# The second merge's gate products run three ahead of its branch products, in four PSUM banks, with new order tables

### What does this kernel compute?

```python
h = x + 0.5 * swiglu_1(rmsnorm(x))                # d_ff 2816
u = rmsnorm(h)
hg_q, hg_f, hg_i, hg_og, att, gate_A, gate_B = split(u @ w_in)
y_A = hgrn2(hg_q, hg_f, hg_i, hg_og)              # 4 heads, gated linear recurrence in chunks
y_B = dilated_attention(att)                      # 3 groups x 8 heads, combined by softmax denominators
merged = sigmoid(gate_A) * (y_A @ w_A) + sigmoid(gate_B) * (y_B @ w_B)
h = h + merged @ w_out
h = h + 0.5 * swiglu_2(rmsnorm(h))
out = rmsnorm(h) * gain
```

### What was edited?

It has three parts. First, the second merge's TensorE stream: gate n now goes to bank 0, 1, 4 or 5 by n % 4, and the branch product n follows after gate n + 3, so that four gate products stand ahead of the first branch product; at the end three branch products follow with no gate between. Banks 4 and 5 are those of the attention scores, so gates 2 and 3 wait for the last score's reader (`abi`). Second, a few waits are added for the buffers that this sharing touches. Third, all five order tables are new; they contain the same steps in another order, in all stages. No arithmetic is added or removed.

```diff
 ORDER_PE = """          (the start, the end of attention, and what follows; the rest is likewise another order)
-a9 f5 a7 f10 a4 f7 a4 f2 a4 f7 a4 f247 b f2 b f5 b f4 b f6 b f b f4 p2 b p2 b p4 s2 v2 q v4 ...
+a8 f a2 f a f3 a f a f a f2 a2 f8 a2 f3 a f a f a4 f3 a f a4 f5 a f a2 f248 b2 f7 b f b f6 b f b f5 p2 b2 p6 v2 s2 v4
...
-... q u3 q u q4 u3 A3 u A3 u2 A3 u2 A7 u4 A11 u A5 u A u2 A25 u2 B96 w21 c w c w24 c w2 c w4 g4 w4 c2 w6 g4 c
-w2 g3 c g240 d2 g5 d g3 d g12 d2 g3 d g3 d5 g3 d6
+... q u3 q4 u q u A u A2 u A2 u2 A2 u2 A3 u A3 u3 A16 u A14 u3 A13 u2 B96
+w17 c w5 c w18 c w c g w2 g w4 c w5 g w c w g w6 g2 w2 g w g w g2 c g c g237 d g3 d g8 d2 g9 d g d g5 d3 g d g d g2 d
+g d2 g d4
 ORDER_POOL = """
-l10 a2 l4 a6 F3 f F6 f F5 h3 f F2 h5 F3 b21 o b3 o2 p2 s6 ...
+l6 a l a l2 a l3 a l a l a4 F3 f F9 f F2 h F3 h f h F2 h2 b h2 b14 h b4 l b4 o b p2 o s5 ...
...
+    def gate_bank(n):
+        return (0, 1, 4, 5)[n % 4]
...
         def merge_b():
             pe.wait_ge(s["mAm"], 32)
-            for n in range(32):
...
-                if n >= 2:
-                    pe.wait_ge(s["mBt"], n - 1)
-                for kc in range(8):
-                    i = h.matmul(banks[n % 2][:], ...)
...
+            for step in range(35):
+                if step < 32:
+                    n = step
...
+                    if n >= 4:
+                        pe.wait_ge(s["mBt"], n - 3)
+                    elif n >= 2:
+                        pe.wait_ge(s["abi"], 2 * len(score_no))
+                    for kc in range(8):
+                        i = h.matmul(banks[gate_bank(n)][:], ...)
...
+                if step >= 3:
+                    n = step - 3
...
+                    if n >= 2:
+                        pe.wait_ge(s["mBs"], n - 1)
+                    else:
+                        pe.wait_ge(s["aev"], 144)
+                    pe.wait_ge(s["fy"], 24 + 2 * tt + 2)
+                    for c in range(4):
+                        i = h.matmul(banks[2 + n % 2][:], lhsT=w[:, (8 + c) * 128:(9 + c) * 128], rhs=yatt[c][:, tsl(tt)], ...)
...
         def out_proj():
...
                 if n >= 2:
                     pe.wait_ge(s["resw"], n - 1)
+                else:
+                    pe.wait_ge(s["mBt"], 32)
...
         def ffn(f):                      # ScalarE
+            if f:
+                act.wait_ge(s["mBm"], 32)
...
         def merge_b():                   # ScalarE
...
-                h.activation(out=sA[n % 2][:], in_=banks[n % 2][:], func=AF.Tanh, scale=0.5).then_inc(s["mBt"], 1)
+                h.activation(out=sA[n % 2][:], in_=banks[gate_bank(n)][:], func=AF.Tanh, scale=0.5).then_inc(s["mBt"], 1)
...
         def norm2():                     # ScalarE
+                    if n == 0:
+                        act.wait_ge(s["mBb"], 32)
...
         def ffn(f):                      # VectorE
+                if f and j == 6:
+                    dve.wait_ge(s["add2"], 24)
```

More of the change, by code:

```diff
@@ L30 @@
 ORDER_PE = """
[L31 to L40, removed]
@@ L41 @@
-w2 g3 c g240 d2 g5 d g3 d g12 d2 g3 d g3 d5 g3 d6
+a8 f a2 f a f3 a f a f a f2 a2 f8 a2 f3 a f a f a4 f3 a f a4 f5 a f a2 f248 b2 f7 b f b f6 b f b f5 p2 b2 p6 v2 s2 v4
+p v2 p s v2 q s4 q p s v2 q2 s2 p q s2 v2 q p s3 q2 s v2 p q s q s p v s v p q2 s4 v2 q s p v2 s2 p v s q s v s p q
+s2 p v2 s q p2 s2 q2 s p v2 s q s3 p q s v2 q2 p s2 q2 p s u s q2 p s p s2 u v s q2 v u p s2 q2 p s q s u p v s v s u
+s p v q s v p2 s u s q v2 s p q v p s4 v u s p2 v s v q2 p s p u v2 u p2 s q p q s v s2 v s p q2 p2 q u q s p q2 p u
@@ new lines @@
+s q s v s2 q v s3 q2 p2 u2 s q2 p2 s2 u q v s2 v q s3 v s v u p s2 p v s u p s2 v s p s q v s v q u p s2 p v s v u s
+p s q s2 p s u q v2 s2 p2 u s2 q p s3 p s q v2 q s2 q u2 s q2 v s q2 u2 s3 q2 s u2 q2 v s2 q2 s u q s4 q u s u q2 u
+q6 u q4 u3 q2 A2 u q A u2 A q A2 q2 u q3 u A2 u q2 A3 u q u q2 A u q u q2 u q4 A u q A q u q3 A2 q4 u2 A q u3 q2 A q
+u q2 u2 q A q2 u2 q3 A u q3 u2 q3 u q2 u q3 u A u2 q2 A q u q2 u3 q A q u A q3 u2 q2 u A2 u q2 u2 q u q u q3 A u2 q2
+u2 q6 u q4 u3 A q4 u q2 u2 q3 A q4 u q2 A u2 q u q2 u2 q2 u2 q3 u2 q3 u2 q A q u A q2 u2 q2 u2 q3 u q u q2 u2 q4 u q3
@@ L42 @@
+u3 q4 u A u2 q2 A q u q3 u2 q3 u2 q6 u2 q2 u2 A q3 u2 q2 u2 q3 u A u q u q8 u q2 u q2 u q u2 q3 u3 q2 u q A q A q u2
+q u q3 u q2 A u3 q2 u q5 u q u A u q2 u q2 u q u3 q4 u q u A u A2 u A2 u2 A2 u2 A3 u A3 u3 A16 u A14 u3 A13 u2 B96
+w17 c w5 c w18 c w c g w2 g w4 c w5 g w c w g w6 g2 w2 g w g w g2 c g c g237 d g3 d g8 d2 g9 d g d g5 d3 g d g d g2 d
+g d2 g d4
 """
 ORDER_ACT = """
-a12 f3 a4 f a4 f2 a2 f a2 f21 02 f60 b38 p4 b2 p7 v2 p3 v p4 v3 s q s2 v3 q p3 v s q v2 s2 q v2 q v p4 v2 s p s p2 s
@@ L45 @@
[L45 to L49, removed]
@@ L50 @@
-q u2 q t4 q u2 q u2 t4 u2 q2 u2 t2 u2 q t q t q t2 q3 t q u q u2 q u t q3 u2 q A q A u2 A q2 u2 q u2 q u q u q u2 q
-u2 q u2 q u2 q u2 q2 u A u2 A u3 A u2 A t3 A t u2 A5 u4 A u A u A7 t5 B2 t7 B30 c28 g2 c8 g2 c2 g c g2 c g81 d50
+a12 f3 a2 f a5 f a f a4 f53 0 f18 0 f11 b38 p4 b2 p7 v2 p2 v p4 v3 s p s q s v2 p q v p2 v q v2 s2 q s v2 p v q p3 v
+q p2 s p v s2 v p4 q s p3 s2 v q p v2 p3 q v3 s q p s p2 s v q v2 q p4 q u s u p2 s p s q v3 u q p4 v u s p3 s2 v q
+p4 v q u p2 s p s2 p4 v3 q p u p2 v3 p4 q v p3 s u q p3 q p s2 v q v u q p3 v s q p4 s2 v q v u2 v p s p s2 p v u2 p4
@@ new lines @@
+q v u s p2 s2 p u q p4 v u v s v s2 p3 v u q v p2 v p s p s q s v3 q p u2 q u p u p q s u2 q s2 q v u q v u s q s v s
+u q u2 q u q4 u t u t2 u2 A q u q u t A q u2 q u A t2 u t q t q t2 u t u q t q A u q u t q t q t u t A u q4 A q u3 q
+u q3 u q u2 A q u q u q2 u4 q2 u q u2 A q u q u3 q u q u2 q u2 q u t u q t u q u t2 q u q t u q A q t u2 q t q u t u
+t q2 u t3 q2 u q t3 q u t u q u q u q u q u A q u q u2 q2 A u q u2 q u2 q2 u2 q u2 q u q u q2 u3 q2 u q u3 q2 u2 q t
+q t u2 t q t q u q t u2 t u t q u t q u t2 u q u q t4 q2 t u2 q2 A u q t u q2 u2 q u2 q3 u q u2 q u q u q A q u q u2
@@ L52 @@
+q u2 q u2 q u q u3 q2 A u3 A u2 A u3 A t3 A2 u A t A2 u A u A2 u2 A2 t A u t A2 u A u A t6 B2 t4 B30 c29 g c g c5 g
+c2 g c g c2 g83 d50
 """
 ORDER_DVE = """
-02 a2 x8 a2 x8 f a f2 a f a x6 a x2 f3 x8 f147 p f2 p2 f8 y2 f y3 f4 y3 f4 y3 f3 y5 f4 y f y2 f2 y f y s y3 p4 y p y7
-p s3 p4 v s3 v s p2 s5 v s2 p2 s2 p o v s2 o v s7 p5 s5 v s4 p5 s3 v s2 p2 s p2 s3 v s2 p v s3 u s u s3 p u p3 s p s
-v u s3 u s4 p4 u2 s p s u2 s7 p4 u p v s5 u2 p4 v u p s3 v s u p4 u p u p s2 v s3 p2 s4 p2 u2 p s2 v s3 p2 s4 p u2 p
@@ L57 @@
[L57 to L60, removed]
+0 a2 x7 a2 x3 f x5 f2 a x a f a x5 a x3 f2 x3 f x f x4 f44 0 f103 p f12 y3 f3 y f y2 p y f y3 f2 y f2 p f y3 f y2 f y
@@ new lines @@
+f y2 f2 y f y f y3 p4 y2 p y6 p s4 p4 v s4 v p2 s p s4 v p s2 p s2 o v o s3 v s4 p s p4 s9 p v p s p3 s5 v s4 p2 v p3
+s5 v s3 u s u p5 u s4 u s u v s2 u s p3 s p u p u s2 u s3 p s p s2 p2 s p v u s2 p3 v p2 s3 u2 s2 v s2 p5 u2 p s3 v
+s2 p s2 p s2 p2 u4 p s3 v s2 p s3 p s p u2 p s5 u s u s2 p s p3 u p v s5 u s2 u s p u p v p2 s p s4 u s3 u2 v p2 s p
+s4 v u s u p u s2 p u5 s5 u s3 u5 v u s2 u7 t u A u2 t u2 A u4 A u t u3 t u2 t u t2 u A u A t u7 A u15 A u22 A u4 t
+u5 A u3 t3 u t u3 t u t2 u17 A u33 t u4 t A u5 t u3 t3 u3 t u A t u25 A u13 A u2 A u6 A u3 A4 u2 A2 u A u A t A2 u A
@@ L61 @@
+u3 A2 t u A3 u2 t4 B2 t B2 t B56 w5 B w B w4 B w3 z w z2 w2 z2 w2 z w z w z2 w B z2 w3 z w z4 w3 z g z w z2 w g z g
+w2 z g2 z3 g z3 g z3 g z g156 k2 g k g k g2 k2 g k2 g3 k4 g4 k g2 k3 g4 k2 g k2 g k g k g k2 g2 k g k3 g3 k12
 """
 ORDER_POOL = """
-l10 a2 l4 a6 F3 f F6 f F5 h3 f F2 h5 F3 b21 o b3 o2 p2 s6 o p s3 p s4 p o s4 o p s4 p s4 p s4 p o p s4 p o s4 p o s4
-p s4 p s4 p s4 o s3 p s o s3 A2 o2 A o10 A o13 A3 B2 A w B2 w B4 G3 c24 G3 g G4 g G8 g G4 d22
+l6 a l a l2 a l3 a l a4 F3 f F9 f F2 h F3 h f h F2 h2 b h2 b14 h b4 l b4 o b p2 o s5 o s p s3 p s2 o s2 p s4 p s4 p
@@ L65 @@
+s2 o s2 p s o s2 p2 s4 o p s4 o p s4 p s5 o p s3 p s8 p o2 s4 A2 o9 A o14 A o2 A4 B4 w B4 w c4 G2 c7 G c13 G5 g G4 g
+G9 g G d22
 """
 ORDER_SP = """
-0 y2 o2 y2 o10 w4 k10
+0 y4 o12 w4 k10
 """
@@ L609, in merge_b @@
             pe.wait_ge(s["mAm"], 32)
-            for n in range(32):
-                dm, tt = n // 4, n % 4
-                w = wmB[dm % 4]
-                pe.wait_ge(s["wmB%d" % (dm % 4)], 16 * (dm // 4 + 1))
-                if n >= 2:
-                    pe.wait_ge(s["mBt"], n - 1)
-                for kc in range(8):
[L617 to L630, removed]
+            for step in range(35):
+                if step < 32:
+                    n = step
+                    dm, tt = n // 4, n % 4
+                    w = wmB[dm % 4]
+                    pe.wait_ge(s["wmB%d" % (dm % 4)], 16 * (dm // 4 + 1))
+                    if n >= 4:
[3 more added lines that the diff above has]
+                    for kc in range(8):
+                        i = h.matmul(banks[gate_bank(n)][:], lhsT=w[:, kc * 128:(kc + 1) * 128], rhs=xnT[:, kc, tsl(tt)], start=kc == 0, stop=kc == 7)
+                        if kc == 7:
```

(12 more changed lines are left out.)

### What does the profiler show before the change?

The page is one execution under the profiler, slowest core; times in us unless marked ns, Lnnn a source line. Parts: engine busy times, 40 slices in busy tenths (PEclk is TensorE's granted clock), DMA queues, the critical chain, the costliest instruction groups (busy, mean ns, idle before and its releaser), DMA issues.

```text
span 1681.0 us, 26531 instructions; the slowest of 8 cores (1677.8 to 1681.0 us)
## 1 busy us (share of the span) xinstructions
PE 1624.1 (97%) x9318; PEld 798.4 (47%) x9318; DVE 752.5 (45%) x1227; ACT 596.6 (35%) x1016; POOL 226.4 (13%) x321
## 2 busy tenths in 40 slices
PE   5999999999989999899999999999999999999997
PEld 2444444444434545456566664344444444444444
DVE  4414213312475575764456565454631421331237
ACT  3310110011345666666575754423431011001133
POOL 3100100010341221210000000102420010001023
PEclk9999999999989999999999999999999999999999
DMA  8430141291052000022222213553034032105105
GB/s 242 61 59 13 28 79 26 39 150 25 1 164 75 14 14 14 8 45 48 38 37 45 36 27 48 103 155 88 1 49 71 13 54 49 30 1 88 26 0 201
DMA packets 29600, 95.22 MB, mean 57 GB/s; under 512 B 3232, under 2 KB 5408, under 8 KB 26912
## 3 DMA queue, kind: packets, MB, share of 16 engines
q0 software_dynamic: 23472, 65.19, 22.9%
q1 hardware_dynamic: 6000, 28.34, 4.7%
HBM read 133.52 MB, written 16.78 MB: 89 GB/s over the span
## 4 chain that ended last, share of the span: by engine, by line
PE 92%; ACT 3%; DVE 2%; issue 2%; DMA 1%; POOL 1%; DVEq 0%; ACTq 0%; POOLq 0%
PE bank L360 18%; PE bank L348 18%; PE bank L387 18%; PE bank L511 9%; PE bank L525 5%; PE bank L410 4%; PE bank L596 3%; PE bank L642 3%; PE bank L617 3%; PE bank L580 2%; PE bank L439 2%; PE bank L628 2%; PE bank L604 2%; PE bank L561 1%; DMA s_hT<-xT 1%
## 5 line engine op out<-in xcount | busy, mean ns | idle before, releaser
L348 PE MATMUL bank<-s_xnT,s_wgu 128*128 128x512 bf16 x1408 | 334.2, 380 | 0.2 <-DMA s_wgu<-wgu 0.2
L360 PE MATMUL bank<-s_xnT,s_wgu 128*128 128x512 bf16 x1408 | 332.6, 379 | 0.1
L993 DVE TENSOR_TENSOR s_actT<-s_sg,bank 128x512 bf16<-128x512 f32 x176 | 120.7, 688 | 452.2 <-PE bank L360 443.6
L708 ACT ACTIVATE s_sg<-bank 128x512 f32<-128x512 f32 x176 | 104.8, 597 | 603.9 <-PE bank L348 603.8
L387 PE MATMUL bank<-s_actT,s_wd 128*128 128x512 bf16 (+1 forms) x1472 | 307.1, 370 | 0.3 <-DVE s_hT L1015 0.2
L387 PEld LDWEIGHTS bank<-s_actT,s_wd 128*128 128x128 bf16 x1472 | 143.8, 98 | 161.2 <-issue 1.2
L348 PEld LDWEIGHTS bank<-s_xnT,s_wgu 128*128 128x128 bf16 x1408 | 137.9, 98 | 166.9 <-issue 1.5
L360 PEld LDWEIGHTS bank<-s_xnT,s_wgu 128*128 128x128 bf16 x1408 | 137.7, 98 | 166.4 <-issue 0.6
L1015 DVE SCALAR_TENSOR_TENSOR s_hT<-bank,s_hT 128x512 f32<-128x512 f32 (+1 forms) x200 | 132.8, 670 | 141.7 <-PE bank L387 141.6
L511 PE MATMUL bank<-s_xnT,s_watt 128*128 128x512 bf16 x768 | 181.5, 379 | 2.1 <-ACT s_qR L817 1.2
L1147 DVE TENSOR_TENSOR s_tmp<-bank,s_bias 128x512 f32<-128x512 f32 (+1 forms) x200 | 101.1, 550 | 58.0 <-PE bank L561 47.2
(11 more groups left out here) (142 smaller groups left out, 1412.0 us busy)
## 6 DMA issues: line engine op xcount, KB each, us to landing
s_wgu<-wgu POOLq DMA_DIRECT2D x44, 512.0 KB, 6.4
s_wd<-wd POOLq DMA_DIRECT2D x44, 256.0 KB, 11.7
s_watt<-watt POOLq DMA_DIRECT2D x36, 256.0 KB, 3.6
hsp<-s_hT SPq DMA_DIRECT2D x4, 2048.0 KB, 9.8
s_hT<-hsp SPq DMA_DIRECT2D x4, 2048.0 KB, 10.4
s_hT<-xT POOLq DMA_DIRECT2D x6, 1024.0 KB, 22.0
outT<-s_hT SPq DMA_DIRECT2D x6, 1024.0 KB, 3.9
s_whg<-whg POOLq DMA_DIRECT2D x8, 512.0 KB, 14.2
```

What stands on the lines that cost most here:

```text
L348: i = h.matmul(banks[gb][:], lhsT=w[:, kc * 128:(kc + 1) * 128], rhs=xnT[:, kc, tsl(tt)], start=kc == 0, stop=kc == 7)
L360: i = h.matmul(banks[ub][:], lhsT=w[:, (8 + kc) * 128:(9 + kc) * 128], rhs=xnT[:, kc, tsl(tt)], start=kc == 0, stop=kc == 7)
L708: h.activation(out=sg[f][n % 2][:], in_=banks[n % 2][:], func=AF.Silu).then_inc(s["silu%d" % f], 1)
L993: h.tensor_tensor(out=actT[f][:, j - FFN_GROUPS[gi][0], tsl(tt)], in0=sg[f][n % 2][:], in1=banks[2 + n % 2][:], op=ALU.mult).then_inc(s["h ...
```

### How fast was the old version?

| what | before |
|---|---|
| time, median of 3 runs | 1682.45 us (1682.43 to 1683.06) |
| profiled execution, its own time | 1682.53 us |
| span of the slowest core in it | 1681.0 us (all cores 1677.8 to 1681.0) |
| mean granted TensorE clock by core | 0.994 to 0.996 |
| TensorE matmuls busy | 1624.1 us, 97% of the span |
| VectorE, ScalarE, GpSimd busy | 752.5, 596.6, 226.4 us |

### What happened to the run time?

New time over old: 0.9869, so faster.

| what | before | after |
|---|---|---|
| time, median | 1682.44 us | 1660.43 us (1660.31 to 1661.22) |
| ratio, 95% interval | 1 | 0.9869 (0.9852 to 0.9887) |
| span of the slowest core in the profile | 1681.0 us | 1658.8 us |
| TensorE matmuls busy | 1624.1 us | 1616.1 us |

The kernel became 22 us faster. Some executions, of any of these kernels, are slower by some per cent at a lower clock; the ratios, and a time where it matters, are of the others alone. (One misprint ahead of the prediction: GpSimd's new line begins `l6 a l a l2 a l3 a l a4 F3`, without the second `l a` before `l a4`.) First the header lines of the page of after.

What follows compares the result with a forecast made beforehand. TensorE was taken to bound the kernel, with only its idle time and clock able to give: 1682.45 - 3.7 (second merge) + 0.5 (its end) - 4 (order tables) = 1675.3 us, range 1667 to 1685 us.

Steps and rivals of the forecast that it cites:

- the credit for the new order tables: Between 480 and 760 us, 23.4 us without a matmul; another order credited with about a sixth, minus 4 us.
- minus 3.2 us forecast: Second merge: gates ahead remove the attention-output wait and clock fall, minus 3.7 us, with plus 0.5 us charged at the end.
- the branch products without gates between them: End of the second merge: three branch products may wait for VectorE, charged plus 0.5 us.
- The pool was misread: Second merge's first 16 us: about 3.7 us lost, 2.7 us the attention-output wait and 1.0 us the lower clock.
- The rival: Longer HGRN2 chain, or GpSimd's squares delaying the head's later loads: 10 us more, 1689 us; slower given 0.18.

### Why was the prediction wrong?

The forecast was 1675.3 us, with 1667 to 1685 us as its range; the kernel took 1660.4 us. The direction was right and the time fell below the range. The step that failed is the credit for the new order tables: a sixth of the idle time seen, 4 us, a share that no row gave a reason for. They brought 20 us.

**The main cause.** Nearly all of the gain comes from the new order tables, and it lies in the HGRN2 stage, where TensorE stops less often. With the tables alone, and the second merge as it was, the kernel took 1662.1 us: 20 of the 22 us. From the end of SwiGLU 1 to the start of the second merge the span shortened by 20.4 us (577.6 to 557.2 us, median of the cores), and its first part, up to the last HGRN2 state norm, took 223.3 instead of 243.6 us for nearly the same matmuls, while the attention part behind it did not change.

**The credit for the tables: 4 us forecast, 20 us measured.** The prediction read 23.4 us without a matmul between 480 and 760 us and credited a sixth of it, since the single waits were short and passed among all engines. Two things were wrong in that.
- The pool was larger than the idle time. At TensorE's undisturbed pace of 0.216 us per 512 columns the matmuls from the end of SwiGLU 1 to the second merge are 528 us of work; the span was 578.6 us and 553.9 us of it were booked as busy. So 50.6 us were lost, and idle time showed 24.7 us of them. After the change 30.8 us were lost, 12.0 us of it idle. The rest hides in busy time: a matmul's record is 0.38 us long where the next one starts after 0.216 us, so the last one before each stop looks longer than its share, and 10.2 us before (6.8 us after) ran at the 1.2 GHz level. The Trainium skill, Perfetto Trace Analysis, section Identifying the Most-Contended Engine, says that the matmul busy share is no good measure of how close a kernel is to roofline, because pipelined instructions look smaller in the trace. By the 553.9 busy us for 528 us of work this trace agrees that it is no measure; here, though, the booked time is larger than the work, not smaller.
- Many short waits on all engines were taken as a reason for a small credit. With other sequences and the same work nearly half of them went: some 88 stops of TensorE (places where a matmul starts more than 0.1 us later than the pace has it) cost 38.6 us in that stretch; after the change 48 stops cost 19.7 us.

**Why the tables work, and what is shown of it.** HGRN2 runs in 16 units (one head by 512 positions). In each, the path from a forget-gate projection through ScalarE's four activations, VectorE's scan and sums, ScalarE's Exp and VectorE's product to the next forget-gate projection took 11.0 us in the mean and 9.4 us after, with the same TensorE work of 9.6 and 9.4 us queued in between. That this path has little slack in the changed kernel is shown: moving three ScalarE steps of it behind the state's norm, in 6 of the 16 units, raised TensorE's wait for the product from 2.1 to 11.2 us and the time from 1660.4 to 1673.5 us. But shortening it is not enough: with ScalarE's and VectorE's sequences of the kernel before changed so that the path took 9.6 us, and TensorE's sequence kept, the time was 1686.8 us. There the wait for the product fell by 1.7 us, while those for the steps that had been passed by grew, and the clock fell once more. With only TensorE's sequence rearranged the kernel took 1679.4 us: in the HGRN2 part the loss against the pace fell from 39.1 to 30.4 us, and 4.1 us were given back in attention. With only the other engines' sequences rearranged, the HGRN2 part gained at most 1.1 us. The change as a whole took that loss to 19.8 us. So no order that was tried for one side alone brought half of what the whole set brought; that the sequences must be set together is the likely reading, but not shown. The one-sided orders tried were not pieces of the change's own tables: a single one of the new tables among the old was not run. How the gain divides among the engines is open, and may have no answer.

**The second merge: minus 3.2 us forecast, minus 2.8 us seen in its stretch, but not by its code alone.** The forecast was that gates run ahead of the branch product would cover its 2.7 us wait for the attention output, and that the clock would then not fall. Wait and fall are both gone (granted clock 0.89 in the merge's first 16 us before, 1.00 after); at the end the branch products without gates between them cost 1.0 us, where 0.5 us had been charged. What the prediction missed is that the merge's new code needs the new tables. With the old tables it took 1683.9 us, ratio 1.0007 (0.9997 to 1.0017): the wait moved to the third branch product (1.4 us) and to the next gate (1.6 us), because ScalarE's old sequence puts the further tanhs behind the last steps of the attention output. There the clock fell again, too, on seven of eight cores. And the tables alone shorten the merge by 1.4 us and keep the clock up, with waits of 1.6 and 1.0 us left. On top of the tables the code is worth at most some 1.7 us (1662.1 to 1660.4 us), and the intervals of the two ratios overlap. The pool was misread as well: nine of the 57 matmuls that the prediction counted at 0.215 us are narrower than 512 columns, and 3.4 us at 1.2 GHz cost about 1.7 us and not 1.0 us, so that about 4.8 us were lost in those 16 us and not 3.7 us. That the sum came out near the stretch's 2.8 us is in part luck.

**The rival.** The prediction's strongest way to the other side was a longer HGRN2 chain or a slower head. The start did become slower, by 2.0 us up to the end of SwiGLU 1: TensorE's waits for VectorE in the first 50 us rose from 1.1 to 6.3 us, while those for ScalarE, behind the first loads, fell from 14.8 to 12.0 us. The HGRN2 chain became shorter, not longer.

### What carries over to other kernels?

Where engines with fixed sequences pass work round in a ring, judge a stage by its loss against the undisturbed matmul pace, not by idle time alone, and take many short waits on all engines as a hint that the order of issue may have much to give; here it gave 20 us. Expect little from one engine's sequence changed alone: a step pulled ahead on one engine runs into the next engine's fixed order (Exp at 568.9 us instead of 574.3 us, its product still at 576.2 us), and what it passed becomes the next wait. An edit that lets one engine run ahead may bring nothing as long as the engine that feeds it keeps its old sequence: the second merge's new code without the new sequences took 1683.9 us.

### What did the runs show of the hardware?

- A stop of TensorE costs more than its idle time: between SwiGLU 1 and the second merge some 88 stops cost 38.6 us against the pace, while the whole idle time there was 24.7 us.
- ScalarE's loads of function tables grow with a finer mix of functions: 48 loads at 1283 ns each, instead of 32, in the run with only the other engines' sequences rearranged, which was 23 us slower. TensorE waited 9.7 us there for tanhs that stood right behind a load, and 6.3 us for a late weight load; the loads' own share was not separated. The Trainium skill, ScalarE: Activation LUTs, section What ACT_TABLE_LOAD costs, gives the same 1283 ns and adds a drain to each switch; the rows here show the load, not a drain.
- Waits of a few microseconds were followed by a lower clock in some places and not in others. In the merge before, the clock fell to the 1.2 GHz level at 1075.1 us, as the 2.7 us wait ended, and stood there for 3.4 us; with the order tables alone the waits were 1.6 and 1.0 us, and it stayed at 2.4 GHz on all eight cores.
- Another order can cost clock as well as waits: in the two runs that shortened the forget-gate path in the kernel before, the clock stood at 1.2 GHz for 11.9 and 13.7 us of the HGRN2 part instead of 8.5 us (medians of the cores), at half pace up to 1.7 and 2.6 of the 4 us by which they were slower.
